# Ten mixed fill points in heads 2, 4 and 6 of an HGRN2 layer, and the sample outputs moved ahead of one of them

**Profiler page.** How to read it: one execution, slowest core, us unless ns; L and a number is a source line. 1 busy time by engine, 2 the same in 40 slices (tenths; PEclk the granted TensorE clock), 3 DMA queues, 4 the chain that set the end, 5 groups by cost and what they waited for, 6 DMA issues and landing times.

```text
span 3267.5 us, 60335 instructions
## 1 busy us (share of the span) xinstructions
PE 3098.6 (95%) x24038; PEld 2914.9 (89%) x24038; DVE 1881.3 (58%) x2725; ACT 700.0 (21%) x1177; POOL 1577.2 (48%) x1376
## 2 busy tenths in 40 slices
PE   7999999988999999999999988999999999999998
PEld 6889888878999999998999965656999999999997
DVE  4664656668755565557431347676176556555675
ACT  3111201114101110114110135565041011001142
POOL 5121212213777777773323344333347787778722
PEclk9999999988999999999999999999999999999999
DMA  3111101101111111111122356565211111111112
GB/s 107 46 41 41 47 33 47 47 28 40 46 39 51 52 51 39 51 51 51 48 85 92 131 198 232 201 221 211 81 40 39 52 45 54 42 51 45 65 39 73
DMA packets 73627, 241.26 MB, mean 74 GB/s; under 512 B 10098, under 2 KB 19314, under 8 KB 73074
## 3 DMA queue, kind: packets, MB, share of 16 engines
q1 hardware_dynamic: 65682, 214.72, 18.5%
q10 hardware_dynamic: 7776, 24.11, 2.0%
HBM read 212.46 MB, written 26.35 MB: 73 GB/s over the span
## 4 chain that ended last, share of the span: by engine, by line
PE 79%; DVE 10%; POOL 4%; DMA 2%; issue 2%; ACT 1%; SPq 1%; POOLq 0%; DVEq 0%; ACTq 0%
PE psum L1958 23%; PE psum L1963 22%; PE psum L1962 22%; DVE xl L1369 2%; PE psum L2465 2%; PE psum L2376 1%; PE psum L2398 1%; DVE h L1360 1%; POOL wl L706 1%; PE psum L2074 1%; DMA raw<-out_kT_out 1%; DMA h<-in_v_cache 1%; PE psum L2428 1%; PE psum L2443 1%; POOL wh L704 1%
## 5 line engine op out<-in xcount | busy, mean ns | idle before, releaser
L1958 PE MATMUL psum<-xh,wh 128*128 128x352 f32 x3392 | 1119.3, 330 | 31.8 <-POOL wl L706 14.2
L1963 PE MATMUL psum<-xh,wl 128*128 128x352 f32 x3392 | 1096.5, 323 | 0.0
L1962 PE MATMUL psum<-xl,wh 128*128 128x352 f32 x3392 | 1096.3, 323 | 0.0
L704 POOL CAST wh<-raw 128x512 fp32r<-128x512 f32 (+1 forms) x340 | 275.1, 809 | 1098.5 <-PE psum L1958 1074.1
L1958 PEld LDWEIGHTS psum<-xh,wh 128*128 128x128 f32 x3392 | 644.0, 190 | 54.1 <-issue 32.3
L1962 PEld LDWEIGHTS psum<-xl,wh 128*128 128x128 f32 x3392 | 645.8, 190 | 2.1
L1963 PEld LDWEIGHTS psum<-xh,wl 128*128 128x128 f32 x3392 | 643.4, 190 | 0.0
L706 POOL TENSOR_TENSOR wl<-raw,wh 128x512 fp32r<-128x512 f32 (+1 forms) x340 | 579.7, 1705 | 27.2
L1958 PE MATMUL psum<-ah,wh 128*128 128x352 f32 x1248 | 420.4, 337 | 45.2 <-DVE h L1360 21.4
L1962 PE MATMUL psum<-al,wh 128*128 128x352 f32 x1248 | 411.2, 330 | 0.0
L1963 PE MATMUL psum<-ah,wl 128*128 128x352 f32 x1248 | 411.2, 329 | 0.0
(11 more groups left out here) (247 smaller groups left out, 4159.4 us busy)
## 6 DMA issues: line engine op xcount, KB each, us to landing
raw<-in_wstream SPq DMA_DIRECT2D x180, 512.0 KB, 3.2
h<-in_kT_cache SPq DMA_DIRECT2D x64, 512.0 KB, 5.2
h<-in_v_cache SPq DMA_DIRECT2D x64, 512.0 KB, 5.3
work<-in_wstream SPq DMA_DIRECT2D x40, 512.0 KB, 3.6
h<-in_xT SPq DMA_DIRECT2D x3, 1408.0 KB, 11.2
out_kT_out<-work ACTq DMA_DIRECT2D x8, 528.0 KB, 2.7
out_vT_out<-work ACTq DMA_DIRECT2D x8, 528.0 KB, 2.7
qT_scratch<-work ACTq DMA_DIRECT2D x8, 528.0 KB, 2.7
```

The source lines that it names most:

```text
L704: nc.gpsimd.tensor_copy(hi, src).then_inc(split_hi, 1)
L1958: ins = mm(out, wh[:, slot, ws], mh, start=first, stop=False, skip_group_check=resumed)
L1962: mm(out, wh[:, slot, ws], ml, start=False, stop=False, skip_group_check=resumed)
L1963: return mm(out, wl[:, slot, ws], mh, start=False, stop=last, skip_group_check=resumed)
```

**Old kernel.**

| what | value |
|---|---|
| median of 3 runs | 3262.69 us (3258.02 to 3269.07) |
| the profiled execution | 3269.23 us, span 3267.5 us |
| PE busy | 3098.6 us, 95% of the span |
| DVE, POOL, ACT busy | 58%, 48%, 21% |
| chain that ended last | PE 79%, DVE 10%, POOL 4% |
| first layer's mixer, heads 0 to 6 | about 72 to 681 us of the span |

**Task.**

```
proj = xn @ w_in                       # q, f, i (the values), og: 128 columns of each per head
fg = lb + (1 - lb) * sigmoid(f);  lf = log(fg);  kk = 1 - fg;  q = silu(q)
# per chunk, state S per head:
intra = (q k^T with decays, causal) @ v ;  inter = (q * exp(G)) @ S
S_new = exp(g_last) * S + k_dec^T @ v
o = rmsnorm(intra + inter) * g_onorm * silu(og)
h += o @ w_o
```

**Modification.** The table of heads 2, 4 and 6 is rewritten: the 24 joint units, which stood at points 0 to 3, six at each, with the x units behind them, are now spread over points 1, 2, 3, 5, 6 and 7, and x units stand at points 0, 1, 4, 5, 8, 9, 10 and 11. The first units of such a head are now x0 and x1. In every head the nine matmuls of the sample outputs move out of `outputs` into a function of their own that runs behind the state terms, ahead of point 9 (so ahead of x8, and in head 7 ahead of the prompt's outputs); `pe_o` is raised for them first, and ACT copies bank 7 first.

```diff
     if head % 2 or head == 0:
         return [[("x", i)] for i in range(12)]
-    joint = [[("c", m) for m in range(6 * n, 6 * n + 6)] for n in range(4)]
-    return joint + [[("x", i) for i in at] for at in ((0, 1), (2, 3), (4, 5), (6,), (7,), (8,), (9, 10), (11,))]
+    x, c = [("x", i) for i in range(12)], [("c", m) for m in range(24)]
+    return [x[0:2], x[2:3] + c[0:2], c[2:7], c[7:12], x[3:5], x[5:6] + c[12:15], c[15:18], c[18:24],
+            x[6:8], x[8:9], x[9:11], x[11:12]]
...
-                for n, at in enumerate((slice(0, 512), slice(512, TP), slice(TP, T))):
+                for n, (b, at) in enumerate(((7, slice(TP, T)), (5, slice(0, 512)), (6, slice(512, TP)))):
                     act.wait_ge(pe_o, 3 * hd + n + 1)
-                    nc.scalar.activation(o[:, at], bank[5 + n][:, 0:at.stop - at.start], ACT.Copy).then_inc(o_copied, 1)
+                    nc.scalar.activation(o[:, at], bank[b][:, 0:at.stop - at.start], ACT.Copy).then_inc(o_copied, 1)
...
+            def sample_outputs(hd):
+
+                q = Q[hd % 2]
+                pe.wait_ge(att_done, hd + 1)
+                pe.wait_ge(s0_in, 16 * (hd + 1))
+                o = bank[7]
+                mm(o[:, 0:TS], vtok[0:TS, TILES_A, :], att_s[0:TS, :], start=True, stop=False)
+                for b in range(NB):
+                    last = mm(o[:, QS * b:QS * b + QS], S0[:, b, :], q[:, TP + QS * b:TP + QS * b + QS], start=False,
+                              stop=b == NB - 1)
+                last.then_inc(pe_o, 1)
...
                 state_terms(hd)
+                sample_outputs(hd)
                 fill(hd, 9)
                 outputs(hd)
```

More of the change, by code:

```diff
@@ L2118, in outputs @@
                         last.then_inc(pe_o, 1)
[L2119 to L2125, removed]
                 pe.wait_ge(s_done, TILES_A * (hd + 1))
```

**After the run.** Change in run time: -0.83%.

The changed kernel took 3233.03 us (median of 4 runs, 3229.97 to 3238.22), the kernel before 3262.42 us (median of 4). The ratio is 0.9917, with a 95% interval of 0.990 to 0.9934: 29.4 us faster by the medians, 27 by the ratio, 21 to 33 by its interval. The time lies inside the forecast range of 3226 to 3254 us; the forecast of 3240.3, a ratio of 0.993, lies inside the interval and 7 us above the median. The new table differs from the old at nine points, 0 to 8, not at ten as the title has it.

The account below looks back on a forecast made before the run. The prediction took PE to be the bound, losing time to idle waits and half-clock stretches. Terms of -6.0, -4.9 and -11.5 us summed to -22.4, giving 3246.8 against the profiled run and 3240.3 us against the median; range 3226 to 3254.

Parts of the forecast that it names:

- The sum: Whole kernel: idle time -6.0, clock of the units -4.9 and clock of the outputs -11.5 make -22.4 us.
- Waits removed: Heads 2, 4 and 6: PE's waits for al ahead of c0 and for banks at c9, c15, c21 go, 18.6 us.
- Waits added: Heads 2, 4 and 6: new waits at c5 (1.5 us), c10 (0.3) and c18 (2.4), 12.6 us in all.
- Idle term: PE's idle time ahead of joint units: 12.6 us added less 18.6 removed, -6.0 us.
- Clock behind the waits: Joint units of heads 2, 4, 6: slow-clock loss falls from 9.9 to 5.0 us, only c18's wait still costing; -4.9 us.
- Clock at the outputs: Sample states to output sums, heads 0 to 6: parting two thin stretches cuts the loss from 18.5 to 7, -11.5 us.
- The row of the lone wait: Head 3: a lone 2.12 us wait followed by 1.45 us of slow-clock loss, taken for a lone thin stretch.
- The rule of the Trainium skill: Ramp penalty under 1% of span; by it the clock terms shrink to a third, the sum to -11.5 us, 3251.2.
- rival 1: At the outputs the loss is parted, not removed: both thin stretches lose 1.45 us each; -9.1 us, 3253.6; chance 0.12.
- Rival 2: At c12, POOL's cast comes before DVE's diagonals end, so c14 waits 0.8 to 3.2 us; middle 3246 us; chance 0.08.
- Rival 3: Only the waits count, the clock falls elsewhere instead: -6.0 us, 3256.7; chance 0.06.
- rival 4: Slower: each parted thin stretch loses what the joined one loses now, 3.08 us; +13.7 us, 3276.4; chance 0.04.

Follow-up runs that it names:

- the fifth experiment: Changed kernel with x1 moved from point 0 to point 1 in heads 2, 4 and 6, leaving one x unit behind the first scores: 3247.3 us, ratio 0.9948.
- the second profile of the same kernel: The changed kernel run once more, unedited, in the last experiment's job: 3237.2 us, ratio to the kernel before 0.9934.
- the fourth kernel: Changed kernel with the sample outputs put behind the unit of point 9, just ahead of the prompt's outputs: 3243.5 us, ratio to the kernel before 0.9925.
- seventh: Changed kernel with the eight narrow sample-output matmuls spread one by one behind every third matmul of the unit of point 9: 3234.2 us, ratio 0.991.
- ninth kernel: Changed kernel with c2 and c17 moved to other points and the narrow matmuls spread over the unit of point 9: 3216.35 us, ratio 0.9873.
- first: Kernel before with the new table of units alone, sample outputs left where they were: 3252.4 us, ratio 0.9961.
- third: Kernel before, old order, with the eight sample-output matmuls of 4 columns passing 128 columns instead, part of the result left out: ratio 0.9941, 18.9 us faster.
- sixth: Changed kernel with c2 moved from point 2 to point 1 and c17 from point 6 to point 7: 3230.4 us, ratio 0.990.

**Why the prediction was right.**

*The sum.* Forecast -22.4 us; measured -29.4 in the one job and -18.5 in the other, and in the profiles of heads 0 to 6 -29.1. The decomposition held: idle time, the clock behind the waits and the clock at the outputs. Against the profiled 29.1 the sum was 6.7 us too small: 2.5 of it in the idle time, 1.9 in the clock of the units, 0.7 in the clock of the outputs, and 1.6 that I can't place.

*Waits removed: right.* al, c9, c15 and c21 are gone from the waits. The cover of two x units did what the forecast said, and the fifth experiment shows what one would have left.

*Waits added: right in place, 0.6 us a head too long.* c5 waits 1.03 us for the 1.5 taken, c10 0.26 for 0.3, c18 2.30 for 2.4. At c5 the split ended 4.09 us behind c0's first matmul (231.05), the short end of the 4.1 to 4.5 of the sum, and the work of DVE from there to the evacuation was a little shorter than the sum's 2.4 us. POOL and DVE there:

```profile
232.75 2.39 POOL L707 TENSOR_TENSOR wl<-raw,wh 128x1024 fp32r<-128x1024 f32 x1
...
233.87 1.84 DVE L1443 TENSOR_TENSOR work<-work 128x528 f32<-128x528 f32 x1 [0.19 <-PE psum L2077]
235.63 0.70 DVE L1444 TENSOR_TENSOR work<-work 128x528 f32<-128x528 f32 x1
...
237.38 1.36 DVE L1361 TENSOR_TENSOR h<-h,psum 128x352 f32<-128x352 f32 x3
```

The split ended at 235.14, DVE's first product 0.57 us behind it, and the evacuation began at 237.38, 2.24 us behind the split; and PE, with 5.85 us of its own from c0 on, came 0.15 us later than the sum's 5.7. The wait ahead of x7, 0.2 us a head, went as well and had been left out. Idle term -8.5 for -6.0.

*Clock behind the waits: right in kind, mis-sized.* c18's wait brought the clock down in two heads of three, as taken; each cost 1.56 us (7.41 - 5.85), not the 2.51 of the row behind c15 that the sum used. c5 cost none, as taken. That makes 3.1 us for the 5.0 of the sum. That it was just two heads of three is luck: the second profile of the same kernel has it in all three.

*Clock at the outputs: right.* Four heads of seven lose 1.57 us, 6.3 us in all, where the sum took 1.45 in two heads of three, 7. The row of the lone wait was a good stand-in for the size of the loss behind a lone thin stretch. The share of two in three was a guess from another place, and it came out near four in seven, in other heads in the second profile. The sample-state products by themselves lose nothing in any head. These terms make 6.8 and 12.2 of the 20.6 us that the clock gave.

*The rule of the Trainium skill* (TensorE: Matmul & The Clock Gate, "What's actually happening") puts the ramp penalty, for modelling, at under 1% of a typical kernel's span. By the mean granted clock this kernel loses 3.0% before and 2.2% after. The Trainium skill speaks there of the ramp, the slow matmuls before the clock rises. The figures of this kernel add up falls in many places of the span, so the rule is no bound on what a change can win back here, as the prediction took it to be. The clock terms came out at 20.6 us, not at a third of 16.4.

*The rivals.* The loss at the outputs was parted in four heads and gone in three, so rival 1 fails by the sample states, which lose nothing. Rival 2 stayed as near as it was: DVE's diagonals ended at 259.97 and POOL's cast began at 260.05, 0.08 us apart as before.

```profile
258.26 1.71 DVE L1472 TENSOR_TENSOR work<-work 32x256 f32<-32x256 f32 x4
...
260.05 1.04 POOL L705 CAST wh<-raw 128x1024 fp32r<-128x1024 f32 x1 [8.58 <-PE psum L1959]
```

No wait stands at c14. Rival 3 fails by the busy time, rival 4 by the sign. Head 7 was put at nothing, and no gain or loss can be told there: up to its output sums it took 53.7 us before, 52.7 in both profiles of the changed kernel, and 54.8 in the fourth kernel, which has the same code there. All that lies behind head 6 took 2577 to 2594 us over the profiles.

**What to carry to other kernels.**

Split a stretch's time into busy and idle before and after: with the same matmuls in both, look for what the busy time loses in the granted clock; it was 20.6 of 29.1 us here. A PE that counts as busy can still bring its clock down when its matmuls pass few columns; put such matmuls apart, or better among wide ones, where they brought no fall of the clock in any head (the seventh and ninth kernels). With a ring of three banks, count the units at each point against the other engine's own work between two looks at the banks, and look for what else holds that engine up: here it was the weight split on POOL, and moving a unit moved the split with it.

**What the runs showed that I had not expected.**

The same wait is not always followed by a slow clock. PE waits 2.1 us for the product of Q and F in heads 1, 3 and 5 of both kernels; the clock fell behind it in all three of each, and in the ninth kernel, with the same three waits (6.3 us), in none; in the first, third and seventh it fell in one. In the changed kernel c18's 2.30 us brought it down in two heads and not in the third. What decides it was not tried. Chances over heads are therefore a better way to price such a wait than its length alone, and the falls at one place can't be counted from one profile.

A gain of 7 to 10 us in the heads (sixth and seventh kernels) did not show in the median by itself, while both together gave 20.8 us. What lies from head 7 on varied by up to 16 us between profiles, and in two profiles of one kernel by 7. Why that part takes different times was not tried; it holds most of the 2% of clock that is still lost.
